# Moving scans, bias additions, sums of squares and a sample's additions to other places in the written order of a hybrid decoder step

## The chip, the cores and the metric

The kernel runs on the 8 cores of one Trainium2 chip. Every core works on its own share and none waits for another. The metric is the time on the device of the slowest core, in microseconds (us). TensorE is called PE in the rows, its weight loads PEld, VectorE DVE, ScalarE ACT, GpSimd POOL and SyncE SP.

## The reference

One trunk layer of a decoder, for a prompt of 1024 tokens and for 8 samples of 8 new tokens with 4096 past ones:

```
mod = silu(c) @ w_ada + b_ada                      # shift, scale, gate
h = rms_norm(x, norm_w) * (1 + scale) + shift
qa, fa, ia, ga, za, qb, kb, vb, zb = split(h @ w_in)      # nine sections of 512 columns
# group A: gated linear recurrence, 4 heads of 128
logf = log(lb + (1 - lb) * sigmoid(fa)); k_in = (1 - lb) * sigmoid(-fa)
S = decay-weighted sum of k_in x ia; o = q against S; rms_norm(o * sigmoid(ga)) * silu(za)
# group B: differential attention, 4 heads, QK norm, relative bias, paged cache for the samples
a = softmax(q0 k0 + bias) - lam * softmax(q1 k1 + bias); rms_norm(a @ v) * silu(zb)
y = x + gate * (concat(y_a, y_b) @ w_out)
```

Everything is in 32-bit floats. The large products are made of three products each, with the operands split into a high part (rounded to PE's faster 32-bit format) and a rest.

## The kernel before

**Tiling.** A core owns 128 prompt tokens and one sample (8 tokens); the other 896 prompt tokens (`PRE`) it also projects, for keys, values and the recurrence. The list `UNITS` holds 92 projection units, each about 2 to 4 us of PE: `own` (one 128-column block of a section for the core's 136 tokens), `tok` (128 tokens by 256 columns of values), `pre` (keys of the 896 tokens), `all` (forget gates FA, four heads by three thirds of the 1032 tokens), `early` and `late` (output projection). Units write three PSUM banks in turn (`proj`); a unit waits until the one three before it was copied out (`release`).

**The order.** `schedule()` writes one list, `STEPS`, by hand: behind each unit it puts the smaller steps with `put(unit, ...)`. Each of PE, DVE and ACT walks the same list and carries out its own part of every step, in that order, and semaphores tie the parts. So a step's place in the list is its place in three queues. SP walks the list of loads in the order in which PE will use them; its four raw slots come free when the user of the load four before is done (for a split: when `split_ok` and, for values, `vx_used` have come). POOL issues the gathers of the cache pages.

**The steps that are touched**, with the unit numbers that the list gives:

- `xb_sq`, `xb_sum`: ACT squares the second part of x (8 blocks of 128x384), DVE adds them up. PE's sum over them (L1532) was made in `xb_sum(7)`, behind unit 7; `xb_rs` (ACT, unit 8) takes the root.
- `qk_sq`, `qk_sum`, `qk_norm`: squares (L880), PE's sums (L1526) and norm of the own queries (0) and keys (1). Sum 1 stood behind unit 11, ahead of `score(0)`.
- `turn_keys(c)`: DVE turns two gathered key pages of 128x1024 into `KTs` (L1195) once `score(c-1)` has read it. `score(c)`: PE's 32 small products (L1560), which wait for `transposed` and, from c = 2, for `biased` of two before. `add_bias(c)`: DVE adds the bias to the scores (L1182). `h_split` fills the own columns of `hT` (L836, L1078). Score 2 stands behind unit 14, score 3 behind unit 15.
- `vx_mm`, `vx_sum(n)`: PE makes the sample's values from the raw weights (L1520), ACT copies them (L874), DVE adds three partial rows (L1120). 0 is for VB, 1 for IA; 1 uses the PSUM bank `W[:, 4]`, which `b_sum` and `b_out` use before it and `ends_turn` behind it.
- `split(r)`: ACT rounds a weight block (L813), DVE takes the rest (L1114). Splits 12 to 15 are for IA, from unit 60 on.
- `b_out` (unit 50): ACT's Ln and Exp for the norm of group B (L750, L751, semaphore `brs_ok`), then DVE's multiplications (L1291 to L1293).
- `f_scan(h)` (units 50, 53, 56, 59): ACT switches its table and takes the logarithm (L948), DVE scans (L1303 to L1305), ACT takes Exp (L951), DVE multiplies (L1308). `f_turn(h)`: PE turns the result (L1677).
- `ends`, `ends_turn`, `lev_d(0)`: the decays at the end of the chunk (DVE L1317 to L1321, ACT L959 to L962), their turn on PE in two parts, four for the prompt (L1684) and four for the sample (L1688), and the first level's differences (DVE L1338, ACT L971, L972).

Three waits of PE (L1517, L1681 and L1682, L1686) are part of the working:

```
# vx_mm, for split 12:      if VX.index(r) == 4: pe.wait_ge(s["brs_ok"], 1)
# ends_turn, first part:    pe.wait_ge(s["end_m"], 1); pe.wait_ge(s["gate_ok"], 1)
# ends_turn, second part:   pe.wait_ge(s["vx_ok"], 4)
```

Of the kernel before, what the change touches and what calls it, by code (L numbers as in the profile page):

```python
# [28 lines left out]
KT_N = DM // P  # L29
# [39 lines left out]
XB = PRE - XA  # L69
# [100 lines left out]
def first_unit(sec, kind):  # L170
    return next(i for i, u in enumerate(UNITS) if u[1] == sec and u[0] == kind)


def schedule():

    steps, after = [], {}

    def put(unit, *what):
        after.setdefault(unit, []).extend(what)

    q0, kb = first_unit(QB, "own"), first_unit(KB, "own")
    va = UNITS.index(("tok", VB, 1, 0))
    vr, k0, z0 = va + 4, first_unit(KB, "pre"), first_unit(ZA, "own")
    pre = [i for i, u in enumerate(UNITS) if u[0] == "pre"]

    def pieces(unit, start, end, last):

        for n in range(start, end):
            put(unit, ("h_val", n), ("h_hi", n))
            if n > last[0]:  # L190
                put(unit, ("h_lo", n - 1))
        if end == last[1]:
            put(unit, ("h_lo", end - 1))

    a, b, c = (0, 8), (8, 16), (16, 24)
    pieces(-1, 0, 4, a)
    put(q0, ("split", 0))
    pieces(q0, 4, 6, a)
    put(q0 + 1, ("split", 1))
    pieces(q0 + 1, 6, 8, a)  # L200
    put(q0 + 2, ("vx_mm", 0))
    put(q0 + 3, ("vx_mm", 1))
    pieces(q0 + 3, 8, 10, b)
    pieces(kb, 10, 16, b)
    put(kb + 1, ("split", 2), ("qk_sq", 0))
    put(kb + 2, ("split", 3), ("qk_sum", 0))
    put(kb + 2, ("vx_mm", 2))
    put(kb + 4, ("vx_mm", 3))
    put(va + 2, ("vx_sum", 0))
    for k in range(KT_N):  # L210
        put(kb + 1 + k // 3, ("xb_sq", k), ("xb_sum", k))
    put(kb + 3, ("qk_norm", 0))
    put(kb + 4, ("xb_rs", 0), ("turn_keys", 0))
    pieces(kb + 5, 16, 19, c)
    pieces(kb + 6, 19, 21, c)
    put(kb + 6, ("qk_sq", 1))
    put(kb + 7, ("qk_sum", 1))
    pieces(kb + 7, 21, 22, c)
    pieces(va, 22, 24, c)
    put(va, ("qk_norm", 1))  # L220
    put(va + 2, ("h_split", 0))
    score_at = [kb + 7, va + 1, va + 2, va + 3, vr, vr + 1, vr + 2, vr + 3, vr + 4]
    for c in range(NCH + 1):
        u = score_at[c]
        put(u, ("score", c))
        put(u, ("turn_keys", c + 1))
        if c:
            put(u, ("add_bias", c - 1))
    put(score_at[NCH], ("add_bias", NCH), ("s_max", 0))
    put(k0, ("s_turn", 0), ("s_turn", 1))  # L230
    put(k0 + 1, ("s_value", 0), ("s_value", 1), ("s_turn", 2), ("s_turn", 3))
    put(k0 + 2, ("s_value", 2))
    put(k0 + 3, ("s_value", 3), ("s_turn", 4), ("s_turn", 5))
    put(k0 + 4, ("s_value", 4))
    put(k0 + 5, ("s_value", 5), ("s_turn", 6), ("s_turn", 7))
    put(k0 + 6, ("s_value", 6), ("s_value", 7), ("s_turn", NCH))
    put(k0 + 7, ("s_value", NCH), ("s_out", 0))
    for n in range(2 * H):
        put(pre[n], ("key_sq", n))
        put(pre[n] + 1, ("key_sum", n))  # L240
    put(k0 + 7, ("a_score", 0))
    put(k0 + 8, ("s_sel", 0), ("a_score", 1))
    put(k0 + 9, ("a_score", 2), ("a_soft", 0))
    put(k0 + 10, ("a_turn", 0), ("a_score", 3))
    put(z0, ("a_turn", 1), ("a_score", 4), ("a_soft", 1))
    put(z0 + 1, ("a_value", 0), ("a_score", 5))
    put(z0 + 3, ("a_turn", 2))
    put(z0 + 4, ("a_turn", 3))
    put(z0 + 5, ("a_value", 1), ("a_score", 6), ("a_soft", 2))
    put(z0 + 7, ("a_turn", 4), ("a_score", 7))  # L250
    put(z0 + 8, ("a_turn", 5))
    put(z0 + 9, ("a_value", 2), ("a_soft", 3))
    put(z0 + 12, ("a_turn", 6))
    put(z0 + 13, ("a_turn", 7))
    put(z0 + 15, ("a_value", 3))
    f0, i0 = first_unit(FA, "all"), first_unit(IA, "tok")
    put(f0, ("z_gates", 0))
    put(f0 + 1, ("b_sq", 0))
    put(f0 + 2, ("b_sum", 0), ("b_out", 0))
    for h in range(H):  # L260
        put(f0 + 3 * h + 2, ("f_scan", h))
        put(f0 + 3 * h + 4 + h // 3, ("f_turn", h))
    for k in range(KT_N):
        put(f0 + 1 + k, ("gate_mm", k))
    put(f0 + KT_N + 1, ("gate_mod", 0))
    put(f0 + KT_N + 3, ("gate_turn", 0))
    put(i0, ("vx_sum", 1))
    put(i0, ("ends", 0))
    put(i0 + 2, ("ends_turn", 0))
    for n in range(len(LEVELS)):  # L270
        put(i0 + 1 + n, ("lev_d", n))
        put(i0 + 2 + n, ("lev_m", n))
        put(i0 + 3 + n, ("lev_p", n))
    n = i0 + 3 + len(LEVELS)
    put(n, ("diag", 0))
    put(n + 1, ("window", 0))
    put(i0 + NT + 1, ("s_start", 0))
    put(n + 2, ("o", 0))
    put(n + 3, ("o_sum", 0))
    put(n + 4, ("y", 0))  # L280
    e0 = i0 + 2 * (NT + 1)
    put(e0, ("s_start", 1))
    put(e0 + 1, ("o", 1))
    put(e0 + 3, ("o_sum", 1), ("y", 1))
    put(e0 + KT_N - 1, ("state", 0))
    split = 4
    steps += [("h_own", 0)] + after.pop(-1)
    for i, unit in enumerate(UNITS):
        steps.append(("unit", i))
        while split < len(HEAVY) and LAST[split - WS] <= i:  # L290
            steps.append(("split", split))
            if HEAVY[split][0] == IA:
                put(i + 1, ("vx_mm", split))
            split += 1
        steps += after.pop(i, [])
    assert not after, after
    return steps


STEPS = schedule()  # L300


# [27 lines left out]
def program(nc, stack, a, outs):  # L330
# [5 lines left out]
    def sem(name):  # L336
        return stack.enter_context(nc.semaphore(name))
# [14 lines left out]
    ident, ones, blk = cst[:, C_ID:C_ID + P], cst[:, C_ONE:C_ONE + P], cst[:, C_BLK:C_BLK + P]  # L352
# [61 lines left out]
    sqb = [region[:, PRE + XB * j:PRE + XB * (j + 1)] for j in range(SQB)]  # L414
# [35 lines left out]
    W = stack.enter_context(nc.psum_tensor("work", [P, 5, 512], F32))  # L450
# [21 lines left out]
    s = {n: sem(n) for n in names.split()}  # L472
# [262 lines left out]
    def _(act):  # L735
# [67 lines left out]
        def xb_rs(_):  # L803
            act.wait_ge(s["sq_used"], 2)
            rsqrt(rsx[:, XA:PRE], W[:, 0, 0:XB], DM, s["rsx_ok"])
# [9 lines left out]
        def h_own(_):  # L815
            act.wait_ge(s["amp_ok"], 1)
            for k in range(OWN_D, KT_N):
                act_fn(hO[:, k, 0:OWN], hO[:, k, 0:OWN], ACT.Identity, bias=shf[:, k, 0:1],
                       scale=amp[:, k, 0:1]).then_inc(s["ho_act"], 1)
            act.wait_ge(s["ho_dve"], 1)  # L820
            act_fn(hs, hO[:, :, OWN:OS], ACT.Copy).then_inc(s["ho_act"], 1)
# [11 lines left out]
        def h_split(_):  # L833
            act.wait_ge(s["ho_dve"], OWN_D)
            act.wait_ge(s["ho_act"], KT_N - OWN_D)
            act_fn(hT[:, :, 0, PRE:NPOS], hO[:, :, :], ACT.Copy).then_inc(s["hown_hi"], 1)  # L836
# [556 lines left out]
    def _(pe):  # L1393
        mm, turn = nc.tensor.matmul, nc.tensor.transpose
# [3 lines left out]
        for l in range(N_ADA):  # L1398
            k = l // 2
            pe.wait_ge(*slot(l))  # L1400
            if l % 2:

                for c in range(4):
                    ins = mm(W[32 * c:32 * c + 32, 2, :], silu_c[:, k, :],  # L1404
                             raw[:, (l - 1 + c // 2) % RAW, (c % 2) * SEC:(c % 2 + 1) * SEC],
                             start=(k == 0), stop=(k == KT_N - 1))
# [10 lines left out]
            if l in (9, 11, 13):  # L1417

                pe.wait_ge(hot_in, 64)
                for c in range(l - 9, min(l - 7, TCH)):  # L1420
                    w = min(512, NTAB - 512 * c)
                    if c >= 3:
# [3 lines left out]
                       stop=True).then_inc(s["tab_t"], 1)  # L1426
# [99 lines left out]
                ins = mm(to[:, j, :], left, pairs(of)[:, j, :], start=True, stop=True)  # L1526
            ins.then_inc(done, 1)

        def xb_sum(k):
            if k == KT_N - 1:  # L1530
                pe.wait_ge(s["sq_added"], 2 * (KT_N - 1))
                mm(W[:, 0, 0:XB], ones, sqb[0], start=True, stop=True).then_inc(s["sq_used"], 1)  # L1532

        def qk_sum(j):
            pe.wait_ge(cst_in, 32)
# [222 lines left out]
        def state(_):  # L1758
            pe.wait_ge(s["ors_ok"], 2)
            for h in range(H):  # L1760
# [2 lines left out]
                ins = mm(W[:, 1, hs], KDs[0:QS, h, :], vx[0:QS, hs], start=True, stop=True)  # L1763
            ins.then_inc(s["ds_done"], 1)

        part = {f.__name__: f for f in (unit, xb_sum, vx_mm, qk_sum, score, s_turn, s_value, s_sel, gate_mm, gate_turn, key_sum,
                                        a_score, a_turn, a_value, b_sum, f_turn, ends_turn, lev_p, diag, s_start, o,
                                        o_sum, state)}
        for step, n in STEPS:
# [109 lines left out]
```

## Time and profile before

| | |
|---|---|
| time, median of 3 runs | 424.39 us (421.01 to 427.64) |
| the profiled execution | 416.49 us, span 414.7 us on its slowest core (core 0) |
| spans of the 8 cores | 402.4 to 414.7 us |
| busy: PE / PEld / DVE / ACT / POOL | 360.9 / 309.5 / 176.0 / 141.8 / 54.2 us (87 / 75 / 42 / 34 / 13 %) |
| chain that ended last | PE 68 %, DMA 10 %, DVE 9 %, ACT 5 %, issue 4 % |
| moved | 66.70 MB, mean 161 GB/s |

PE is busy nearly all the time from 50 us on. What an edit of the order can change is PE's idle stretches, and the stretches behind them in which its clock is granted at the lower of its two levels (1.2 instead of 2.4 GHz). All times below are those of core 0 unless another is named.

### The profile page before, as it was taken

The page shows a single profiled execution, that of the slowest core. Times are in us where ns is not written, and L with a number is a line of the kernel's source. Part 1 is how long each engine was busy: PE and PEld are TensorE (multiplying, and loading weights), DVE is VectorE, ACT ScalarE, POOL GpSimd, SP SyncE. Part 2 cuts the span into 40 slices and gives each one's busy share as a digit, 9 for nine tenths or more (in the row PEclk, how much of TensorE's full clock was granted, in tenths as well). Part 3 has the DMA queues.
Part 4 walks back from the last instruction along what each step waited for, and adds up shares of the span by engine and source line. Part 5 has one row for each costly group of instructions (what it writes and reads, how often), then busy time and mean ns, then how long its engine had stood idle before and what let it go on. Part 6 is the DMA issues. An engine that isn't in the chain of part 4 may idle for free.

```text
span 414.7 us, 7593 instructions; the slowest of 8 cores (402.4 to 414.7 us)
## 1 busy us (share of the span) xinstructions
PE 360.9 (87%) x3192; PEld 309.5 (75%) x3192; DVE 176.0 (42%) x416; ACT 141.8 (34%) x271; POOL 54.2 (13%) x67
## 2 busy tenths in 40 slices
PE   1064879779979899999999999998999879999996
PEld 0030268678868798887679889987889769999995
DVE  0123468577886512152376240045533864221014
ACT  2221335534410223241643332464575452111110
POOL 0000000731431408610133000000000000000001
PEclk9995559689999999999999999999999969999999
DMA  6997789999355638781326567315231000030163
GB/s 147 245 264 267 226 298 291 314 274 337 113 196 155 213 145 290 225 307 70 104 62 201 171 203 198 108 52 201 91 128 38 2 2 2 3 131 2 39 200 120
DMA packets 21842, 66.70 MB, mean 161 GB/s; under 512 B 4576, under 2 KB 5794, under 8 KB 21808
## 3 DMA queue, kind: packets, MB, share of 16 engines
q1 hardware_dynamic: 15344, 45.03, 34.7%
q0 software_dynamic: 5824, 21.04, 15.4%
q8 instruction: 25, 0.41, 0.4%
q10 hardware_dynamic: 640, 0.15, 0.2%
q14 instruction: 9, 0.07, 0.1%
HBM read 63.48 MB, written 2.72 MB: 160 GB/s over the span
## 4 chain that ended last, share of the span: by engine, by line
PE 68%; DMA 10%; DVE 9%; ACT 5%; issue 4%; SPq 2%; DVEq 0%; ACTq 0%; PEldq 0%
DMA raw<-w_ada 8%; PE proj L1478 7%; PE proj L1504 7%; PE proj L1496 7%; PE proj L1505 6%; PE proj L1506 6%; PE proj L1497 6%; PE proj L1498 6%; PE proj L1448 3%; DMA raw<-w_in 3%; PE work L1560 2%; PE work L1404 2%; PE work L1595 2%; PE work L1736 2%; PE work L1659 1%
## 5 line engine op out<-in xcount | busy, mean ns | idle before, releaser
L1496 PE MATMUL proj<-Wh,hT 128*128 128x256 f32 x256 | 76.5, 299 | 0.0
L1497 PE MATMUL proj<-Wl,hT 128*128 128x256 f32 x256 | 72.7, 284 | 0.3 <-issue 0.3
L1498 PE MATMUL proj<-Wh,hT 128*128 128x256 f32 x256 | 72.6, 283 | 0.0
L1478 PE MATMUL proj<-hO,raw 128*128 128x136 f32 x384 | 53.8, 302 | 5.0 <-DMA raw<-w_in 3.6
L1478 PEld LDWEIGHTS proj<-hO,raw 128*128 128x128 f32 x384 | 51.2, 209 | 8.2 <-issue 7.5
L1504 PE MATMUL proj<-hT,Wh 128*128 128x344 f32 (+2 forms) x160 | 56.2, 351 | 0.0
L1505 PE MATMUL proj<-hT,Wh 128*128 128x344 f32 (+2 forms) x160 | 54.2, 339 | 0.1
L1506 PE MATMUL proj<-hT,Wl 128*128 128x344 f32 (+2 forms) x160 | 54.0, 338 | 0.0
L1496 PEld LDWEIGHTS proj<-Wh,hT 128*128 128x128 f32 x256 | 49.1, 192 | 3.1 <-issue 2.5
L1497 PEld LDWEIGHTS proj<-Wl,hT 128*128 128x128 f32 x256 | 49.2, 192 | 1.1 <-issue 1.0
L1498 PEld LDWEIGHTS proj<-Wh,hT 128*128 128x128 f32 x256 | 49.0, 192 | 0.0
L1404 PE MATMUL work<-raw,small 128*32 128x512 f32 x64 | 14.3, 980 | 28.3 <-DMA raw<-w_ada 28.3
L858 ACT ACTIVATE region<-proj 128x256 f32<-128x256 f32 x32 | 12.2, 380 | 74.3 <-PE proj L1498 61.9
L1504 PEld LDWEIGHTS proj<-hT,Wh 128*128 128x128 f32 x160 | 30.0, 188 | 6.2 <-issue 4.6
L1506 PEld LDWEIGHTS proj<-hT,Wl 128*128 128x128 f32 x160 | 30.1, 188 | 1.6 <-issue 0.3
L1505 PEld LDWEIGHTS proj<-hT,Wh 128*128 128x128 f32 x160 | 30.1, 188 | 1.4
L1114 DVE TENSOR_TENSOR Wl<-raw,Wh 128x1024 fp32r<-128x1024 f32 x13 | 15.7, 1223 | 33.6 <-ACT Wh L813 31.5
L1404 PEld LDWEIGHTS work<-raw,small 128*32 128x32 f32 x64 | 1.7, 132 | 36.0 <-issue 24.7
L730 POOL DMA_DIRECT2D sp<-region x1 | 0.6, 574 | 183.0 <-DVE region L1381 183.0
L1195 DVE STREAM_TRANSPOSE region<-region 128x1024 uint32<-128x1024 uint32 x16 | 18.9, 1222 | 8.1 <-PE work L1560 8.1
L657 POOL DMA_INDIRECT region<-cache_k,idx x16 | 15.7, 982 | 29.9 <-DVE region L1195 23.7
L744 ACT ACT_TABLE_LOAD x10 | 12.8, 1283 | 18.5 <-PE work L1677 7.0
(240 smaller groups left out, 530.6 us busy)
## 6 DMA issues: line engine op xcount, KB each, us to landing
raw<-w_in SPq DMA_DIRECT2D x37, 512.0 KB, 4.9
raw<-w_ada SPq DMA_DIRECT2D x24, 512.0 KB, 5.9
raw<-w_out SPq DMA_DIRECT2D x8, 384.0 KB, 3.7
region<-x_first SPq DMA_DIRECT2D x4, 512.0 KB, 15.3
region<-up_scratch POOLq DMA_DIRECT2D x4, 448.0 KB
region<-w_in SPq DMA_DIRECT2D x3, 512.0 KB, 6.0
region<-x_second SPq DMA_DIRECT2D x4, 384.0 KB, 8.7
raw<-w_out SPq DMA_DIRECT2D x2, 512.0 KB, 4.6
```

The costliest lines, as they stand in the source:

```text
L657: pool.indirect_dma_start(out=key_slot(n), out_offset=None, in_=cache_k, in_offset=bass.IndirectOffsetOnAxis(ap=idx_k[:, n:n + 1], axis=0) ...
L744: nc.scalar.preload_act_table_set(name)
L1114: tt(Wl[:, r % WS, :], weights_in(r)[0], Wh[:, r % WS, :].bitcast(F32), ALU.subtract).then_inc(s["split_ok"], 1)
L1195: nc.vector.transpose(KTs[:, (n % 2) * 2 * SEC:(n % 2 + 1) * 2 * SEC].bitcast(U32), key_slot(n).bitcast(U32)).then_inc(s["transposed"], 1)
L1404: ins = mm(W[32 * c:32 * c + 32, 2, :], silu_c[:, k, :], raw[:, (l - 1 + c // 2) % RAW, (c % 2) * SEC:(c % 2 + 1) * SEC], start=(k == 0), ...
L1478: ins = mm(bank[:, 0:OS], w[:, k * P:(k + 1) * P], hO[:, k, :], start=(k == 0), stop=(k == KT_N - 1))
L1496: mm(out, hT[:, k, 0, tok], wh, start=(k == 0), stop=False)
L1497: mm(out, hT[:, k, 0, tok], wl, start=False, stop=False)
L1498: ins = mm(out, hT[:, k, 1, tok], wh, start=False, stop=(k == KT_N - 1))
L1504: mm(bank[:, 0:c1 - c0], wh, hT[:, k, 0, c0:c1], start=(k == 0), stop=False)
L1505: mm(bank[:, 0:c1 - c0], wh, hT[:, k, 1, c0:c1], start=False, stop=False)
L1506: ins = mm(bank[:, 0:c1 - c0], wl, hT[:, k, 0, c0:c1], start=False, stop=(k == KT_N - 1))
```

## The change

No operation is added or removed; steps stand elsewhere in the list. PE's product of `xb_sum(7)` becomes a step `xb_mm` of its own, behind unit 8 and its `vx_mm(3)`. `qk_sq(1)` goes ahead of the pieces of hT behind unit 10, `qk_sum(1)` from behind unit 11 to behind unit 12. `add_bias(c-1)` goes ahead of `turn_keys(c+1)`. `vx_sum(0)` goes from unit 14 to unit 15, behind the key turn; `vx_sum(1)` from unit 60 to unit 62, between `f_turn(3)` and `ends_turn`. `f_scan(h)` goes from behind `split` (and for head 0 from behind `b_sum` and `b_out`) to directly behind its unit.

```diff
-    put(va + 2, ("vx_sum", 0))
-    put(kb + 4, ("xb_rs", 0), ("turn_keys", 0))
+    put(kb + 4, ("xb_mm", 0), ("xb_rs", 0), ("turn_keys", 0))
     pieces(kb + 5, 16, 19, c)
+    put(kb + 6, ("qk_sq", 1))
     pieces(kb + 6, 19, 21, c)
-    put(kb + 6, ("qk_sq", 1))
-    put(kb + 7, ("qk_sum", 1))
     pieces(kb + 7, 21, 22, c)
+    put(va, ("qk_sum", 1))
...
         put(u, ("score", c))
-        put(u, ("turn_keys", c + 1))
         if c:
             put(u, ("add_bias", c - 1))
+        put(u, ("turn_keys", c + 1))
+    put(va + 3, ("vx_sum", 0))
...
-        put(f0 + 3 * h + 2, ("f_scan", h))
...
-    put(i0, ("vx_sum", 1))
     put(i0, ("ends", 0))
+    put(i0 + 2, ("vx_sum", 1))
     put(i0 + 2, ("ends_turn", 0))
...
         steps.append(("unit", i))
+        if unit[0] == "all" and unit[3] == 2:
+            steps.append(("f_scan", unit[2]))
         while split < len(HEAVY) and LAST[split - WS] <= i:
             steps.append(("split", split))
...
-        def xb_sum(k):
-            if k == KT_N - 1:
-                pe.wait_ge(s["sq_added"], 2 * (KT_N - 1))
-                mm(W[:, 0, 0:XB], ones, sqb[0], start=True, stop=True).then_inc(s["sq_used"], 1)
+        def xb_mm(_):
+            pe.wait_ge(s["sq_added"], 2 * (KT_N - 1))
+            mm(W[:, 0, 0:XB], ones, sqb[0], start=True, stop=True).then_inc(s["sq_used"], 1)
```

## Rows read from the trace of the kernel before

**Rows 1.** Spans and mean granted clock of the cores.
```profile
core 0: 414.7 us, clock 0.946
```

**Rows 2.** Timeline of PE: start us, us, engine, line, tiles, count, [idle before <-releaser].
```profile
86.97 0.92 PE L1532 MATMUL work<-region,cst 128*128 128x384 f32 x2 [2.14 <-DVE region L1011]
...
100.53 1.16 PE L1526 MATMUL work<-region,cst 128*128 128x272 f32 x4 [0.83 <-issue]
...
113.23 1.08 PE L1560 MATMUL work<-region 128*32 128x128 f32 x32 [0.62 <-DVE small L1182]
...
119.83 1.08 PE L1560 MATMUL work<-region 128*32 128x128 f32 x32 [2.49 <-DVE small L1182]
...
285.64 0.98 PE L1677 MATMUL work<-cst,region 128*128 128x128 f32 x7 [1.49 <-DVE region L1308]
...
334.62 1.11 PE L1684 MATMUL work<-cst,region 128*128 128x128 f32 x4 [4.53 <-DVE region L1321]
```

**Rows 3.** The clock: the page's 40 slices; PE's timeline; two stretches, cores 1 and 0.
```profile
PEclk9995559689999999999999999999999969999999
...
75.67 3.96 PE L1478 MATMUL proj<-hO,raw 128*128 128x136 f32 x16 [3.60 <-DMA raw<-w_in]
...
94.84 2.02 PE L1478 MATMUL proj<-hO,raw 128*128 128x136 f32 x16
...
109.90:114.00 4.10, 4.10 (x46) 3.73 (x47) 2.76 (x6) 0.00 (x0) 1.54 (x3) 0.59 0.83 250
...
334.60:340.20 5.60, 5.58 (x26) 5.25 (x27) 4.10 (x14) 2.71 (x7) 0.00 (x0) 0.50 0.01 3
```

**Rows 4.** Timeline of DVE, 85 to 116 us.
```profile
85.70 1.22 DVE L1011 TENSOR_TENSOR region<-region 128x384 f32<-128x384 f32 x2 [1.75 <-ACT region L801]
...
95.96 0.62 DVE L1105 SCALAR_TENSOR_TENSOR hT<-region,small,hT 128x384 fp32r<-128x384 f32 x1 [0.75 <-issue]
...
102.83 2.37 DVE L1195 STREAM_TRANSPOSE region<-region 128x1024 uint32<-128x1024 uint32 x2 [2.02 <-PE work L1560]
...
113.54 2.13 DVE L1120 TENSOR_TENSOR region<-work,region 8x512 f32<-8x512 f32 x3 [0.45 <-ACT region L874]
```

**Rows 5.** Timelines of ACT, DVE and PE around unit 50, 274 to 286 us.
```profile
274.43 1.06 ACT L813 ACTIVATE Wh<-raw 128x1024 fp32r<-128x1024 f32 x1
275.51 1.28 ACT L744 ACT_TABLE_LOAD   x1
276.80 0.71 ACT L750 ACTIVATE region<-work,small 128x544 f32<-128x544 f32 x1
...
278.11 1.24 ACT L948 ACTIVATE region<-region,small 128x1032 f32<-128x1032 f32 x1
283.51 0.95 ACT L951 ACTIVATE region<-region 128x896 f32<-128x896 f32 x1 [4.16 <-DVE region L1305]
...
281.41 2.07 DVE L1305 TENSOR_TENSOR_SCAN region<-negm,region 128x896 f32<-128x896 f32 x1
...
279.55 0.62 PE L1520 MATMUL work<-raw,small 128*8 128x128 f32 x16
```

**Rows 6.** Timelines of ACT, DVE and PE around units 60 to 62.
```profile
327.84 0.57 ACT L874 ACTIVATE region<-work 8x512 f32<-8x512 f32 x1
...
336.31 0.59 ACT L955 ACTIVATE region<-work 128x512 f32<-128x512 f32 x1
...
334.48 0.89 DVE L1338 TENSOR_TENSOR region<-region 128x128 f32<-128x128 f32 x4
...
335.53 0.85 PE L1688 MATMUL work<-cst,region 128*8 128x128 f32 x3
```

**Rows 7.** The load of gate_mm(7) on SP, its use on PE, and landing of raw loads (275:312).
```profile
297.62 0.50 SPq L568 DMA_DIRECT2D raw<-w_ada  x1
...
305.94 0.64 PE L1609 MATMUL work<-raw,small 128*32 128x256 f32 x8
...
DMA to landing us min/median/max: 3.3/4.7/6.9
```

More of the change, by code:

```diff
@@ L1764, in state @@
             ins.then_inc(s["ds_done"], 1)
-        part = {f.__name__: f for f in (unit, xb_sum, vx_mm, qk_sum, score, s_turn, s_value, s_sel, gate_mm, gate_turn, key_sum,
+        part = {f.__name__: f for f in (unit, xb_mm, vx_mm, qk_sum, score, s_turn, s_value, s_sel, gate_mm, gate_turn, key_sum,
                                         a_score, a_turn, a_value, b_sum, f_turn, ends_turn, lev_p, diag, s_start, o,
```

## The prediction

> **What bounds the kernel now.** I read the spans first: the slowest core takes 414.7 us [rows 1], and PE works nearly all of it behind 50 us. So I read the timeline of PE for its idle stretches. Behind unit 7 these of core 0 matter [rows 2]: 2.14 us ahead of the sum over the squares of x, 0.83 us ahead of the key norm's sum, 0.62 and 2.49 us ahead of scores 2 and 3, 1.49 us ahead of `f_turn(0)`, 4.53 us ahead of `ends_turn`. Scores wait for DVE, the last two for the end of a long chain through ACT and DVE. Together 12.1 us. Idle time also costs behind itself: sixteen products of `own` took 3.96 us after an idle stretch of 3.60 us and 2.02 us elsewhere [rows 3]; that is 1.9 us for one fall to the 1.2 GHz level. The slices of core 0 show such falls behind the 2.14 us (the digit 8) and behind the 4.53 us (the digit 6; 0.50 for 5.6 us), none behind 2.49 and 1.49 us; core 1 fell behind its stretch that ends at 109.9 us, to 0.59 [rows 3]. So a stretch of 2.1 to 2.5 us can go either way, 1.49 did not bring one, 3.60 and 4.53 did. PE is the one engine whose time counts; the change moves waits about, and each part is worked out by what PE meets first in its queue.
>
> **Part A, units 7 to 20.** The squares are added up at 85.70 + 1.22 = 86.92 us [rows 4]. PE, which stood idle from 84.8 us, now runs unit 8 (2.0 us at the full clock, as at 94.84 [rows 3]) and `vx_mm(3)` (0.6) first and finds the sum's operand ready, so 2.14 us and the 1.9 us of half clock behind it go; `qk_sum(1)` moved behind unit 12 takes the 0.83 us. PE would reach score 2 at 113.23 - 0.62 - 2.14 - 1.9 - 0.83 = 107.7 us. DVE does not come as far forward. Its queue from 87 us is full but for 0.75 us (0.55 of it because ACT was held by unit 9, which now ends earlier) and 2.02 us ahead of `turn_keys(1)`, for score 0 [rows 4]. Both go: 2.6 us. `add_bias(0)`, some 0.5 us, now stands ahead of `turn_keys(2)`, which ended just ahead of 112.6 us. So score 2 has its keys at 112.6 - 2.6 + 0.5 = 110.5 us: 2.7 us earlier than 113.23, with a **new idle stretch** of 2.8 us on PE. Between scores 2 and 3 `vx_sum(0)`, 2.13 us [rows 4], is gone from DVE's queue; `h_split` (1.2), `add_bias(1)` (0.5) and two turns (2.3) fit into the unit, and the 2.49 us go. `vx_sum(0)` then delays `turn_keys(5)`, about 0.25 us at score 5, against 0.2 and 0.5 us idle there before: even. Sum -5.2 us. Cover if it is gone: gathers, see the second rival.
> The clock behind the new 2.8 us: bounds 0 (as behind core 0's 2.49 us) and +1.9. I take +1.9, since it is longer than a stretch that already brought a fall on core 1. Part A: -3.3.
>
> **Part B, unit 50.** `f_scan(0)` was behind split 12 and `b_out`; now ahead. ACT is free of unit 50's sigmoids at 274.5. New order: table 1.28, Ln of 1.24 from 275.9 to 277.1, DVE's short scans 0.4 and the long one 2.07 to 279.6, Exp 0.95 to 280.6, then the split 1.06 to 281.6, then `b_out`'s Ln 0.71 and Exp to 282.9 [rows 5]. The multiplication behind Exp (1.09) ends at 281.7, so `f_turn(0)` no longer waits: -1.49. But `brs_ok`, which came at about 278.2, now comes at 282.9, and PE's `vx_mm(12)` waits for it, because `b_out` reads the PSUM bank that it writes. PE is there at 279.6 [rows 5]. **New wait 3.3 us**; behind it in PE's queue stand unit 52 and all the rest. +3.3 - 1.5 = +1.8. `b_out`'s multiplications on DVE end at 284.9, hidden: their first reader is the output projection. The clock: 0 to +1.9; 3.3 is nearest to the 3.60 that brought a fall; I take +1.9. The splits' halves themselves cost nothing: splits 12 and 13 are first read by unit 60. The cover is there too for heads 1 to 3, where `f_turn` did not wait: 0.
> A load hangs on it, though. SP may refill the slot of split 13 only behind `split_ok`, which for head 1 comes about 6 us later in relation to PE: 302.3 in place of 296.2 us. Behind it in SP's queue stand the state and the load for `gate_mm(7)`, issued at 297.62 before and at about 303.2 now; PE uses it at 305.94 [rows 7] + 1.8 = 307.8 us, 4.6 us later. Loads there land in 3.3 to 6.9, median 4.7 us [rows 7]: a wait of 0 to 2.3, I take 0.2 with part of the clock's 1.9 as more slack.
> By the Trainium skill (DMA: Bandwidth & Descriptors, the part on issuing engines that are not separate DMA queues) transfers in flight share the same 16 engines. By that the load would be stretched by those beside it towards the 6.9 us, and the sum below would be 2.1 us higher; no row here tells the two apart.
>
> **Part C, units 59 to 62.** The scan of head 3 now precedes split 15: its chain is shorter by 1.06 and 1.09 or so, less the split's DVE half (1.2) that now stands between the multiplication and `ends`. Step by step, from ACT's last sigmoid at 320.7: table, Ln, scans, Exp to 326.7, multiplication to 327.9, split's rest to 329.0, `ends` straight behind, since `vx_sum(1)` (2.13, as the one in [rows 4]) is gone: `end_m` at 332.75 instead of 334.6 [rows 2], 1.87 earlier. PE does the first four turns. The second part waits for `vx_ok` = 4, and that is now late: DVE does `lev_d(0)` 0.89, ACT its two Exp (0.75) and unit 62's copy (0.3), `f_turn`'s copy 0.59, the copy of the sample's values 0.57 [rows 6] and then DVE the three additions 2.13. From 332.7: 333.5, 334.2, 334.5, 335.0, 335.5, 337.65. Before it started at 335.53 [rows 6]. **+2.1 us.** PE idles 2.65 and then 4.0 us in place of 4.53. The clock falls in both, once; unit 63 pays in both: 0 (bounds -1.9 if the first turns keep it up, +1). What follows (the levels) has some 3 us of slack before PE reads it.
>
> **Sum** for core 0: -5.2 + 1.9 + 1.8 + 1.9 + 0.2 + 2.1 = +2.7 us. The profiled execution took 416.49 us; the median of the runs shown is 424.39, 7.9 above. I add the sum to the median: 427.1 us, that is 0.6% slower, nothing that can be told from no change: a measurement of this kernel tells about 2% (8.5 us), no less.
>
> **Rivals.**
> 1. The same waits but no fall of the clock at the new stretches (for it: 2.49 us left core 0's clock up [rows 3]; against: 3.60 and 4.53 did not): 2.7 - 3.8 = -1.1, 423.3 us. With one of two falls 425.2. This is part of my own case, in two states.
> 2. Slower, by the gathers. `turn_keys(1)` begins at about 100.2 in place of 102.83 us. It needs two gathered pages, 1 MB, that nothing had to hurry for. If they land later than 100.2 us, DVE does not come forward, 2.6 us of part A are lost, and the idle stretch at score 2 is 5.4 us: +5.3, 429.7 us. For it: the gathers share the DMA engines with SP's loads of weights and bias. Against: in [rows 4] DVE was kept by PE and ACT there, by no gather. It decides from the moment at which the second page lands behind 101.4 us, when the second turn is due.
> 3. Faster: the two new waits do not bind. If `vx_mm(12)` and the second part of `ends_turn` found their semaphores set, there would be -5.2 at A, -1.5 at B, -4.0 at C (1.87 and 2.13) and 1.9 for the clock at C: -12.6, 411.8 us, 3% faster. For it: each moved step does shorten the chain that the releaser names. Against: ACT's and DVE's queues, above.
> 4. That the change does nothing: the order of the queues does change, so PE's stretch at 86.97 has to go.
>
> **Chances.** My case with rival 1: 0.74 (both falls 0.4, one 0.25, none 0.09). Rival 2: 0.1. Rival 3: 0.06. The rest, 0.1, is for stretches that I did not see, on either side. Range: from -4.4 (no falls and all of C's clock returned) to +7.6 us (rival 2 with the late load), 420 to 432 us; the runs of before lie 3 us to each side of their median already. Faster by over 2% (under 415.9): 0.07. Within: 0.87. Slower (over 432.9): 0.06.
>
> **What would show it.** In the profile after: no idle stretch ahead of L1532; `f_turn(0)` without a wait; PE idle ahead of L1520 in unit 51 with ACT's L751 as releaser, 3.3 us; ahead of score 2 some 2.8 us, for DVE's L1195; two stretches at units 62: ahead of L1684 (2.65) and ahead of L1688 (4.0, DVE L1120). From unit 20 to 49 all times of core 0 some 3.3 to 5.4 us earlier. The prediction is wrong if L1520 or L1688 does not wait, if DVE's turns wait for a gather, or if `gate_mm(7)` waits over 1 us.

## The result, and the profile after

The changed kernel takes 423.97 us (median of 20 runs, 419.70 to 431.35), the kernel before, in 20 runs beside it, 420.0 us. The ratio is 1.0091 [1.0066, 1.0115]: **0.9% slower**, 3.8 us. That is less than the 2% below which this kernel counts as unchanged, but with this many runs the interval excludes zero. The profiled execution took 421.35 us, that of before 416.49. Ratios and intervals, here and below, go by the runs in which neither half of the chip was held at a lower clock; of e4 these are only two. The forecast was 427.1 us, +2.7 us upon a level of 424.39 us; that level, a median of three runs, was itself 4.4 us above the median of twenty.

The page of the changed kernel, of its slowest core (core 3): span and busy times, the granted clock in 40 slices, the chain that ended last, and the spans of two cores.

```profile
span 419.5 us, 7593 instructions; the slowest of 8 cores (410.6 to 419.5 us)
PE 363.3 (87%) x3192; PEld 311.3 (74%) x3192; DVE 176.4 (42%) x416; ACT 142.0 (34%) x271; POOL 54.8 (13%) x67
PEclk9986569899999699999999999989999959999999
PE 58%; DVE 15%; DMA 11%; ACT 7%; issue 5%; SPq 2%; another core or an unknown queue 1%; DVEq 0%; PEldq 0%; ACTq 0%
core 0: 410.6 us, clock 0.958
core 3: 419.5 us, clock 0.939
```

The busy times are those of before within about 2.5 us, as they should be: no operation was added or removed. The chain tells more: PE's share fell from 68% to 58%, and DVE's rose from 9% to 15%. PE waits for DVE and ACT in more places that decide.

The totals of a core are a poor guide here. Core 0 alone is 4.1 us *shorter* than in the profiled execution of before [rows 1], while the kernel is slower; the landing of the first loads and the stretch between score 6 and `f_turn(0)` (150 to 155 us on the eight cores before, 155 to 160 after, with the 3 to 4 us of unit 50 in it) move each core by several us. So I compare stages between two instructions of PE, on all eight cores.

| stage, on PE | before, 8 cores | after, 8 cores | change |
|---|---|---|---|
| `qk_sum(0)` to score 6 | 52.7 to 54.0 | 48.9 to 51.1 | -2.8 (of the means) |
| `b_sum` to `f_turn(0)` | 12.1 on all | 15.2 to 16.4 | +3.1 to +4.3 |
| wait ahead of `gate_mm(7)` | 0 | 1.03 to 3.15 | +1.0 to +3.2 |
| `f_turn(1)` to `f_turn(2)`, with that wait in it | 14.5 on all | 15.5 to 19.9 | +1.0 to +5.4 |
| start of `ends_turn` to PE's end | 75.6 to 76.2 | 79.5 to 81.0 | +4.1, less 1.95 that it starts earlier: +2.1 |

PE's timeline of the changed kernel, core 3 (columns as in [rows 2]), its idle stretches in the stages that were changed:

```profile
83.87 0.91 PE L1532 MATMUL work<-region,cst 128*128 128x384 f32 x2 [0.58 <-DVE region L1012]
107.35 1.08 PE L1560 MATMUL work<-region 128*32 128x128 f32 x32 [2.47 <-DVE region L1196]
281.03 1.04 PE L1521 MATMUL work<-raw,small 128*8 128x128 f32 x16 [3.27 <-ACT region L752]
308.67 0.64 PE L1609 MATMUL work<-raw,small 128*32 128x256 f32 x8 [1.54 <-DMA raw<-w_ada]
335.20 1.07 PE L1684 MATMUL work<-cst,region 128*128 128x128 f32 x4 [2.57 <-DVE region L1322]
340.15 1.01 PE L1688 MATMUL work<-cst,region 128*8 128x128 f32 x4 [3.88 <-DVE region L1121]
```

What [rows 2] showed is gone: 2.14 us ahead of L1532 became 0.58, the 1.49 us ahead of `f_turn(0)` are no more, and 2.49 us ahead of score 3 became 0.97 (nothing on the other seven cores). In their place stand 3.27 us ahead of `vx_mm(12)`, 1.54 us for a load, and 2.57 and 3.88 us in place of one stretch of 4.53 us. The releasers are the ones that the queues' order names: L752 is the Exp of `b_out`, L1121 the sample's additions.

Why PE waits at unit 50 is seen on ACT; timeline of ACT, core 3 of the changed kernel, with the lines of [rows 5] in their new order:

```profile
272.61 1.28 ACT L745 ACT_TABLE_LOAD   x1
273.90 1.25 ACT L949 ACTIVATE region<-region,small 128x1032 f32<-128x1032 f32 x1
277.70 0.95 ACT L952 ACTIVATE region<-region 128x896 f32<-128x896 f32 x1 [2.55 <-DVE region L1306]
278.56 1.04 ACT L814 ACTIVATE Wh<-raw 128x1024 fp32r<-128x1024 f32 x1
279.50 0.69 ACT L751 ACTIVATE region<-work,small 128x544 f32<-128x544 f32 x1
280.23 0.66 ACT L752 ACTIVATE region<-region 128x544 f32<-128x544 f32 x1
```

ACT now stands 2.55 us idle for DVE's scan with the split and `b_out` queued behind it. Exp of `b_out` ends at 280.89 us and PE starts at 281.03. Before, the wait for the scan was as idle (4.16 us in [rows 5]) but nothing that PE wanted was behind it.

The half clock of PE; windows of core 3 (from:to us, length, busy time and count of PE, PEld, DVE, ACT and POOL, granted clock, DMA share, GB/s): the idle stretch, what follows it, and what follows the stretch ahead of L1688.

```profile
277.70:281.00 3.30, 0.07 (x4) 0.00 (x0) 2.31 (x3) 3.15 (x4) 0.00 (x0) 0.95 0.00 0
281.00:285.00 4.00, 3.97 (x29) 3.48 (x30) 1.85 (x3) 0.00 (x0) 0.00 (x0) 0.61 0.48 145
340.10:345.00 4.90, 4.85 (x23) 4.59 (x24) 2.99 (x10) 0.74 (x2) 0.00 (x0) 0.50 0.01 2
```

The mean granted clock of the 4.00 us behind the stretch is 0.61, so most of them ran at the lower level; the first sixteen products, 0.62 us elsewhere, took 1.04 us. The same sign stands in all eight cores' stages (15.2 to 16.4 us, where a stage without a fall would take 12.1 + 3.3 - 1.5 = 13.9 us).

### The profile page after: what moved, and what is told of

It is laid out like the page before. It is cut to its first block, busy times and chain, and to the rows that moved or that the text cites. A ratio compares the mean times of both kernels' runs of the same rounds, so it can differ in the third digit from the quotient of the medians.

```text
span 419.5 us, 7593 instructions; the slowest of 8 cores (410.6 to 419.5 us)
## 1 busy us (share of the span) xinstructions
PE 363.3 (87%) x3192; PEld 311.3 (74%) x3192; DVE 176.4 (42%) x416; ACT 142.0 (34%) x271; POOL 54.8 (13%) x67
## 4 chain that ended last, share of the span: by engine, by line
PE 58%; DVE 15%; DMA 11%; ACT 7%; issue 5%; SPq 2%; another core or an unknown queue 1%; DVEq 0%; PEldq 0%; ACTq 0%
DMA raw<-w_ada 8%; PE proj L1505 6%; PE proj L1479 6%; PE proj L1506 5%; PE proj L1507 5%; PE proj L1497 5%; PE proj L1499 5%; PE proj L1498 4%; DVE region L1196 3%; PE proj L1449 3%; DMA raw<-w_in 3%; PE work L1405 2%; PE work L1595 2%; PE work L1736 2%; DVE region L1268 2%
## 5 line engine op out<-in xcount | busy, mean ns | idle before, releaser
L1505 PE MATMUL proj<-hT,Wh 128*128 128x344 f32 (+2 forms) x160 | 57.9, 362 | 0.0
L1479 PE MATMUL proj<-hO,raw 128*128 128x136 f32 x384 | 52.4, 297 | 4.4 <-DMA raw<-w_in 3.0
L1506 PE MATMUL proj<-hT,Wh 128*128 128x344 f32 (+2 forms) x160 | 55.4, 347 | 0.0
L1507 PE MATMUL proj<-hT,Wl 128*128 128x344 f32 (+2 forms) x160 | 55.3, 346 | 0.0
L1479 PEld LDWEIGHTS proj<-hO,raw 128*128 128x128 f32 x384 | 49.9, 205 | 7.3 <-issue 6.9
L859 ACT ACTIVATE region<-proj 128x256 f32<-128x256 f32 x32 | 12.1, 379 | 71.4 <-PE proj L1499 66.3
L1505 PEld LDWEIGHTS proj<-hT,Wh 128*128 128x128 f32 x160 | 31.1, 194 | 6.6 <-issue 4.8
L1405 PE MATMUL work<-raw,small 128*32 128x512 f32 x64 | 14.2, 974 | 24.6 <-DMA raw<-w_ada 24.6
L1506 PEld LDWEIGHTS proj<-hT,Wh 128*128 128x128 f32 x160 | 31.2, 195 | 1.6
L1507 PEld LDWEIGHTS proj<-hT,Wl 128*128 128x128 f32 x160 | 31.0, 194 | 1.6
```

Of the source, the lines that this page charges most:

```text
L1405: ins = mm(W[32 * c:32 * c + 32, 2, :], silu_c[:, k, :], raw[:, (l - 1 + c // 2) % RAW, (c % 2) * SEC:(c % 2 + 1) * SEC], start=(k == 0), ...
L1479: ins = mm(bank[:, 0:OS], w[:, k * P:(k + 1) * P], hO[:, k, :], start=(k == 0), stop=(k == KT_N - 1))
L1505: mm(bank[:, 0:c1 - c0], wh, hT[:, k, 0, c0:c1], start=(k == 0), stop=False)
L1506: mm(bank[:, 0:c1 - c0], wh, hT[:, k, 1, c0:c1], start=False, stop=False)
L1507: ins = mm(bank[:, 0:c1 - c0], wl, hT[:, k, 0, c0:c1], start=False, stop=(k == KT_N - 1))
```

## The experiments

My theory: three moves, each of which shortens the chain that its releaser names, lengthen another one, because the displaced step feeds a semaphore that PE meets earlier. The rivals were that the gain of the first part is illusory, that one of the two later parts alone decides, or that the waits are real but have slack elsewhere. Each run is compared with runs of the kernel before on the same chip, whose medians were 419.41 us for e1 to e4, 418.55 for e5 to e8, and 419.82 for e9 to e11. Line numbers shift by a few where an edit adds lines.

### e1: units 7 to 20 alone

```diff
# the changed kernel, with f_scan and vx_sum(1) where they were
-        if unit[0] == "all" and unit[3] == 2:
-            steps.append(("f_scan", unit[2]))
+        put(f0 + 3 * h + 2, ("f_scan", h))
-    put(i0, ("ends", 0))
-    put(i0 + 2, ("vx_sum", 1))
+    put(i0, ("vx_sum", 1))
+    put(i0, ("ends", 0))
```

> The kernel before with part A of the change alone (sum over squares behind unit 8, key sum behind unit 12, bias additions ahead of key turns, the sample's first additions behind unit 15). My theory: the waits at units 7 to 15 shrink, one of about 2.5 to 3.8 us stays ahead of score 2, and everything behind is as before: 2.5 to 3.5 us faster. Rival, the gathers: DVE waits for pages, 0 to 1 us faster. Rival, that part A is what made the change slower: 0 to 3 us slower.

Measured 415.41 us, ratio 0.9899 [0.9834, 0.9963], 4.2 us faster. PE of core 0 meets the old waits at the old sizes:

```profile
279.38 0.88 PE L1676 MATMUL work<-cst,region 128*128 128x128 f32 x6 [1.50 <-DVE region L1308]
328.35 0.66 PE L1683 MATMUL work<-cst,region 128*128 128x128 f32 x4 [4.53 <-DVE region L1321]
```

So the first part is a true gain that reaches the end; its size, above the 2.5 to 3.5 us that I expected, is loosely known: the interval, -1.6 to -7.0, holds both the -2.8 that the stages of the whole change give and the forecast's -3.3. The rest of the change gives it all back and more, if the parts add up.

### e2: the four scans alone

```diff
# the kernel before, with
-        put(f0 + 3 * h + 2, ("f_scan", h))
         steps.append(("unit", i))
+        if unit[0] == "all" and unit[3] == 2:
+            steps.append(("f_scan", unit[2]))
```

> The kernel before with all four scans of the forget gates ahead of their splits and nothing else. My theory: PE waits 3.3 us for the norm of group B ahead of vx_mm(12) in place of 1.5 us ahead of f_turn(0), half clock behind it (1.3 us), gate_mm(7) waits 1 to 3 us for its load, and ends_turn is as late as before, since DVE's half of split 15 takes the place of what was saved: 4 to 6 us slower. Rival, that the chain to f_turn is what counts: 1.5 to 3 us faster.

Measured 425.79 us, ratio 1.0164 [1.0101, 1.0226], 6.9 us slower (interval 4.2 to 9.5): above the 4 to 6 us that I expected, with those inside the interval. PE's timeline, core 0:

```profile
279.36 0.62 PE L1521 MATMUL work<-raw,small 128*8 128x128 f32 x16 [3.26 <-ACT region L752]
305.93 0.64 PE L1610 MATMUL work<-raw,small 128*32 128x256 f32 x8 [1.81 <-DMA raw<-w_ada]
334.62 1.12 PE L1685 MATMUL work<-cst,region 128*128 128x128 f32 x4 [4.73 <-DVE region L1322]
```

Three things stand there. The new wait is 3.26 us on this core and 3.26 to 3.28 on every other. The load for `gate_mm(7)` is late, by 0.93 to 2.44 us over the cores. And the wait ahead of `ends_turn` did not shrink (4.73 against 4.53 us). Nor does the scan of head 3 help once `vx_sum(1)` is out of the way: the wait is 2.57 us with it ahead (the whole change, and e4) and 2.37 us with it in its old place (e3, next). The scans are the costly part.

### e3: the sample's additions alone

```diff
# the kernel before, with
-    put(i0, ("vx_sum", 1))
     put(i0, ("ends", 0))
+    put(i0 + 2, ("vx_sum", 1))
     put(i0 + 2, ("ends_turn", 0))
```

> The kernel before with vx_sum(1) moved from unit 60 to unit 62 and nothing else. My theory: the first turns of ends_turn start 2.1 us earlier, the second part starts 4.9 us behind the first in place of 0.9, so 1.5 to 2.5 us slower. Rival, that PE has slack there: 1.5 to 2 us faster.

Measured 421.02 us, ratio 1.0065 [1.0025, 1.0105], 2.7 us slower, a little above the 1.5 to 2.5 us expected. PE's timeline, core 0:

```profile
321.45 0.66 PE L1684 MATMUL work<-cst,region 128*128 128x128 f32 x4 [2.37 <-DVE region L1321]
326.40 1.01 PE L1688 MATMUL work<-cst,region 128*8 128x128 f32 x4 [4.29 <-DVE region L1120]
```

The first turns wait 2.16 us less than before, and the second part waits 4.29 us for the additions: 2.1 us more idle time in all, with no gain behind it. The three parts by themselves sum to -4.2 + 6.9 + 2.7 = +5.4 us, the whole measured +3.8; the intervals are wide enough for that.

### e4: the whole change, scans of heads 0 to 2 taken back

```diff
# the changed kernel, with
-        if unit[0] == "all" and unit[3] == 2:
+        if unit[0] == "all" and unit[3] == 2 and unit[2] == 3:
             steps.append(("f_scan", unit[2]))
+        if h < 3:
+            put(f0 + 3 * h + 2, ("f_scan", h))
```

> The changed kernel with the scans of heads 0, 1 and 2 back behind their splits and behind the norm of group B; head 3 stays ahead. My theory: no wait at vx_mm(12), 1.5 us at f_turn(0), gate_mm(7) finds its load, the two waits of ends_turn stay (2.6 and 4 us): 3.5 to 6 us faster than the changed kernel, 0 to 2 us faster than the kernel before. Rival, that late loads have another cause: gate_mm(7) still waits over 1 us.

Measured 415.63 us (six runs, 414.58 to 424.92), against 419.41 before: about 3.8 us shorter by medians, where the whole change is 3.8 us longer. The two runs that can be compared took 415.57 and 417.25 us, so there is no interval and the size is uncertain. I had expected 0 to 2 us faster than before and 3.5 to 6 us faster than the changed kernel; by medians both gains are larger. In its trace neither `vx_mm(12)` nor `gate_mm(7)` waits, `f_turn(0)` waits its 1.49 us again, and the two waits of `ends_turn` are those of the whole change (2.57 and 3.83 to 4.30 us). What the scans of heads 0 to 2 cost is some 7 to 8 us, by medians alone; e5 and e6, with intervals, sum to 7.7 us.

### e5 and e6: the scan of head 0 alone, the scan of head 1 alone

```diff
# the kernel before; e5, and for e6 head 1 in place of 0
-        put(f0 + 3 * h + 2, ("f_scan", h))
+        if h:
+            put(f0 + 3 * h + 2, ("f_scan", h))
+        if unit[0] == "all" and unit[3] == 2 and unit[2] == 0:
+            steps.append(("f_scan", unit[2]))
```

> The kernel before with the scan of head 0 alone ahead of split 12 and of the norm of group B. My theory: PE waits 3.3 us ahead of vx_mm(12), falls to half clock behind it (about 1.3 us), the 1.5 us ahead of f_turn(0) go, gate_mm(7) finds its load: 2.5 to 3.5 us slower. Rival, that the wait is hidden by slack behind it: 0 to 1 us.

> The kernel before with the scan of head 1 alone ahead of split 13. My theory: no wait of PE goes or comes but the one ahead of gate_mm(7), whose load SP may issue only when split 13 is done: 1 to 3 us of wait, with half clock behind it on some cores, 1.5 to 3.5 us slower. PE is 1.8 us earlier there than with head 0 moved as well, so the wait is no shorter than in the second experiment. Rival, that the load is late because of head 0: no wait, 0 us.

e5 measured 423.5 us, ratio 1.0105 [1.007, 1.014], +4.4 us, above what I expected. e6 measured 421.86 us, 1.0079 [1.0038, 1.012], +3.3 us. The two places are separate: in e5 PE waits 3.26 to 3.27 us at `vx_mm(12)` and never at `gate_mm(7)`; in e6 nothing at `vx_mm(12)`, `f_turn(0)` its 1.49 us, and at `gate_mm(7)` this (PE, core 3):

```profile
305.93 0.64 PE L1612 MATMUL work<-raw,small 128*32 128x256 f32 x8 [0.93 <-DMA raw<-w_ada]
```

and 1.14 to 1.97 us on cores 4 to 7, 1.87 to 3.04 us on cores 0 to 2. So a step that touches no DMA delays one, and the load is late without the scan of head 0. By the order of the queues: ACT's half of split 13 comes later, with it `split_ok`, with that the slot on SP, and `gate_mm(7)`'s load stands behind it (SP's queue of the changed kernel is shown further on). Heads 2 and 3 were not tried alone.

e5 also shows the price of an idle stretch twice. Two cores, the same 3.26 or 3.27 us ahead of the same products; windows of the 4.4 us behind it, first core 0, then core 3 (columns as above):

```profile
275.60:280.00 4.40, 4.40 (x40) 4.18 (x41) 1.79 (x3) 0.00 (x0) 0.00 (x0) 1.00 0.64 223
287.10:291.50 4.40, 4.39 (x28) 3.88 (x29) 1.84 (x3) 0.00 (x0) 0.00 (x0) 0.50 0.49 162
```

Core 0 was granted its full clock and did 40 matmuls, core 3 half of it and 28. The stage from `b_sum` to `f_turn(0)` took 13.9 us on the four cores without the fall, which is 12.1 + 3.3 - 1.5, and 15.4 to 16.6 us on the four with it. A fall costs 1.5 to 2.7 us here.

### e9: the wait of e5 filled with work

```diff
# e5, in vx_mm, ahead of the wait for brs_ok
+                pe.wait_ge(s["a_biased"], 2 * H)
+                for _ in range(15):
+                    mm(W[:, 1, :], Wh[:, HEAVY.index((FA, 1)) % WS, 0:P], hT[:, 0, 0, 0:512], start=True, stop=True)
                 pe.wait_ge(s["brs_ok"], 1)
```

> The fifth experiment (scan of head 0 alone ahead) with 15 more products of 128x512 on PE, which nobody reads, ahead of the wait for the norm of group B: they fill its 3.3 us. If half the loss of the fifth experiment is the clock, PE's idle stretch falls under 0.5 us, the clock stays up in unit 52 and the run is 1 to 2 us faster than the fifth experiment, that is 2 to 3.5 us slower than before. If it is the waiting time alone, it is as slow as the fifth, 4.4 us slower than before.

Measured 421.54 us, ratio 1.0066 [1.002, 1.0112]: +2.8 us against e5's +4.4, on another chip. The two intervals overlap, so the times alone do not prove it. The traces of the stage say more: it takes 14.2 us on all eight cores, PE is not idle there and its clock stays up (core 5, window over the added products):

```profile
280.00:284.00 4.00, 4.00 (x31) 2.92 (x27) 2.97 (x4) 3.17 (x4) 0.00 (x0) 1.00 0.00 0
```

The wait, or the work in its place, is then 14.2 - 12.1 = 2.1 us of loss, the gain at `f_turn(0)` counted in. In e5 the stage loses 1.8 us on the cores without the fall and 3.3 to 4.5 us on those with it; the latter agrees with the +4.4 us of the slowest core. That fits both terms of the forecast's part B, 1.8 us of waiting and 1.9 us of clock, the second only where the clock falls.

### e7: the end mended

```diff
# the kernel before, with vx_sum(1) directly behind ends, and the sample's turns as a step
     put(i0, ("ends", 0))
+    put(i0, ("vx_sum", 1))
     put(i0 + 2, ("ends_turn", 0))
+    put(i0 + 3, ("ends_rest", 0))
...
             ins.then_inc(s["end_t"], 1)
+
+        def ends_rest(_):
             pe.wait_ge(s["vx_ok"], 4)
```

> The kernel before with vx_sum(1) directly behind ends and the sample's four turns of ends_turn a step of their own behind unit 63. My theory: the first turns start 2.1 us earlier (a wait of 2.4 us), nothing waits in the second part, unit 63 follows at once: 3 to 5 us faster, the more so where the shorter wait leaves the clock up. Rival, that the levels behind (L1344 on DVE) are then late and take it back: 0 to 2 us faster, with a wait of PE ahead of the levels' products.

Measured 416.05 us, ratio 0.9932 [0.9901, 0.9963]: 2.8 us faster, just short of the 3 to 5 us that I expected. PE's timeline, core 3:

```profile
332.02 0.66 PE L1685 MATMUL work<-cst,region 128*128 128x128 f32 x4 [2.38 <-DVE region L1322]
335.34 0.60 PE L1691 MATMUL work<-cst,region 128*8 128x128 f32 x4
336.55 0.62 PE L1722 MATMUL work<-region 128*64 128x64 f32 x7 [0.61 <-DVE region L1345]
```

The first wait is the 2.37 us of e3, and the sample's turns wait for nothing, since unit 63 runs ahead of them. The 2.2 us saved are the move's aim, reached without its price. A small new wait of 0.6 us shows at the first level's product. The clock still falls behind the 2.38 us on core 0 (0.62 for 332 to 336 us); the stretch from the first turns to the sample's takes 3.3 us on cores 2 and 3, where it stays up, and 4.7 to 4.9 us on the other six. That may be why the gain is short of the expected one.

### e8: all of it mended

```diff
# the changed kernel with e7's end; heads 1 and 2 scanned where they were
-    put(va, ("qk_norm", 1))
+    put(va + 4, ("qk_norm", 1))
-    put(f0 + 2, ("b_sum", 0), ("b_out", 0))
+        if i == f0 + 2:                       # ahead of split 12
+            steps += [("b_sum", 0), ("b_out", 0), ("f_scan", 0)]
...
# f_scan(3): split 15 inside it, on ACT between the logarithm and Exp,
# on DVE between the scan and the multiplication
+            if h == H - 1:
+                split(len(HEAVY) - 1, True)
```

> Part A with the key norm behind unit 16 in place of unit 12; head 0's scan behind the norm of group B and ahead of split 12; heads 1 and 2 as before; split 15 inside head 3's scan (ACT's half between Ln and Exp, DVE's between the scan and the multiplication); the end as in the seventh experiment. My theory: the wait ahead of score 2 falls under 1 us, f_turn(0) waits about 0.5 us, ends_turn about 1.5 us without a fall of the clock: 10 to 13 us faster than before, 2.4 to 3.1%. Rival, that the slack runs out elsewhere: the gain is that of part A and the end, 6 to 9 us.

Measured 408.77 us (406.86 to 409.29), ratio 0.9739 [0.9677, 0.9802]: **2.6% faster than the kernel before**, 10.9 us, within the 10 to 13 us that I expected. (Ahead of score 2 I had expected less than 1 us; cores 4 to 7 wait 1.17 to 1.45 us.) PE's timeline, core 0:

```profile
275.20 0.98 PE L1687 MATMUL work<-cst,region 128*128 128x128 f32 x7 [0.64 <-DVE region L1319]
281.25 0.64 PE L1619 MATMUL work<-raw,small 128*32 128x256 f32 x8 [0.52 <-DMA raw<-w_ada]
321.68 0.66 PE L1694 MATMUL work<-cst,region 128*128 128x128 f32 x4 [1.45 <-DVE region L1332]
```

`b_out` ahead of the scan keeps `vx_mm(12)` free, and `f_turn(0)` waits 0.64 in place of 1.49 us. The split nested in the pauses of the scan brings the wait ahead of `ends_turn` from 4.53 to 1.45 us; the slices of the page, of the slowest core (core 3), show no half clock behind it. A load that e8 makes late costs 0.48 to 2.33 us ahead of a `gate_mm` on seven cores. The row of the clock:

```profile
PEclk9995669699999899999999999999999999999998
```

### e10 and e11: which of e8's edits count

```diff
# e10: e8 with b_sum, b_out and f_scan(0) where the kernel before has them
# e11: e8 with qk_norm(1) where the changed kernel has it
-    put(va + 4, ("qk_norm", 1))
+    put(va, ("qk_norm", 1))
```

> The eighth experiment with unit 50 as in the kernel before (split 12, sums, norm, scan 0). My theory: the wait ahead of gate_mm(4), 0.5 to 2.3 us in the eighth, was SP held by split 12 and goes; the wait of f_turn(0) is 1.5 in place of 0.64 us: 0 to 1 us faster than the eighth, 11 to 12 us faster than before. Rival: the load is late for want of bandwidth and still waits: 1 us slower than the eighth.

> The eighth experiment with the key norm behind unit 12, where the change has it. My theory: DVE has 2.2 us more ahead of score 2, PE waits 2.5 to 3.8 us there and the clock falls behind it: 2 to 4 us slower than the eighth. Rival: the gathers set the pace, then no difference.

e10 measured 408.99 us, 0.9745 [0.9615, 0.9876], e11 408.95 us, 0.974 [0.9627, 0.9854]. Neither differs from e8 (408.77 us, on another chip). For e10 the trace agrees with the cause I had given: without the shift at unit 50 the small wait of e8 for `gate_mm(4)`'s load is gone, and `f_turn(0)` waits its 1.49 us (1.28 to 1.51 us over the cores): one for the other. For e11 I expected 2 to 4 us slower and **did not find it**. Its trace has the longer waits ahead of score 2 (2.59 to 3.79 us on the eight cores, where e8 has 0.27 to 1.45 us), and its stage from `qk_sum(0)` to score 6 is 2.9 us longer (means 49.9 against 46.9 us), yet the medians differ by 0.2 us. The intervals, some 5 us to each side, cannot exclude 2.9 us, so whether this stage is made good later or only hidden by the spread stays open.

## Why the prediction was right, and where it was not

The sign was right and the size near: +2.7 us forecast, +3.8 us measured [2.8 to 4.8]. PE waits at the places that it named. That the size is so near is partly luck: one term of the sum was far too small, the clock's price came on other cores and at other places than assumed, and the level was off the other way. Two of the signs that were to show it wrong did appear, a wait of over 1 us ahead of `gate_mm(7)` and turns of DVE that wait for a gather. By its steps:

- **Part A.** Waits: 2.14 us gone but for 0 to 0.58; a new one ahead of score 2 of 2.47 to 3.79 us on the eight cores, for 2.8 forecast, with the key turn as releaser. The price of the clock, +1.9, came on six cores and not on cores 1 and 3: 107.30 to 111.00 us of core 3 ran at 1.00 behind 2.47 us, 103.40 to 107.00 us of core 0 at 0.63 behind 3.79 us. Sum -3.3 forecast, -2.8 in the stage (2.5 us on core 0, where I had said 3.3 to 5.4), -4.2 in e1's time.
- **Part B, the wait.** 3.3 us forecast, 3.26 to 3.27 measured on all cores; `f_turn(0)` waits no more. The clock's +1.9 was there on all eight cores of the profiled execution (the stage is 1.3 to 2.5 us above 13.9), on four of eight in e5: right in size, but what decides whether it comes was not found.
- **Part B, the load.** Here **a term failed**: the landing time of one load. I took 0.2 us for `gate_mm(7)` from the median of the landing times, less a slack that I granted for the clock, and named "over 1 us" as what would make the prediction wrong. It waits 1.03 to 3.15 us on the eight cores, above even my upper bound of 2.3 on four of them (2.42 to 3.15 us on cores 4 to 7). On cores 4 and 5 the clock fell behind the wait as well, so that the stretch from `f_turn(1)` to `f_turn(2)` grew by 3.7 and 5.4 us. The reason is in SP's queue of core 3 (issue, engine's queue, line) and in DVE's end of split 13, the release of its slot:

```profile
300.25 1.22 DVE L1115 TENSOR_TENSOR Wl<-raw,Wh 128x1024 fp32r<-128x1024 f32 x1
...
301.54 0.33 SPq L554 DMA_DIRECT2D raw<-w_in  x1
301.91 0.43 SPq L625 DMA_DIRECT2D region<-state  x1
302.38 0.50 SPq L569 DMA_DIRECT2D raw<-w_ada  x1
302.93 0.43 SPq L554 DMA_DIRECT2D raw<-w_in  x1
```

The chain was followed rightly: the slot comes free at 301.47 us, 0.9 us later the load is issued, and PE arrives at 308.67 - 1.54 = 307.13 us, 4.75 us behind the issue, where I had 4.6 us. (More slack from the fallen clock, which I had granted, did not show.) What was mis-sized is the landing, for which I took 4.7 us, the median of all raw loads from 275 to 312 us [rows 7]. The trace of the kernel before has this very load by itself (core 0, instructions of L568 from 296 to 299 us):

```profile
L568 SPq DMA_DIRECT2D raw<-w_ada x1: 504/504/504, 297.6 to 297.6; - x1
DMA to landing us min/median/max: 6.2/6.2/6.2
```

It already took 6.2 us (5.4 to 6.8 us on cores 4 to 7), third of the same four transfers, which there too start within 1.4 us; it was only issued early enough. After the change it takes 6.3 us by its wait on core 3, and 7.9 us on core 7. With the 6.2 us of its own row the term is 6.2 - 4.6 = 1.6 us in place of 0.2, and the sum +4.1, nearer to the +3.8 measured than my +2.7. This row stood in the trace, and I read the row of the group instead. Even it is too short for cores 4 to 7 of the changed kernel, whose loads land after 7.1 to 7.9 us; why they are slower there stays open.

  The Trainium skill (DMA: Bandwidth & Descriptors, "Issuing engines are not separate DMA queues") says that DMAs interleave on the same 16 engines whoever started them. The 6.2 us agree with that; that these transfers slow each other was not tested by a run of its own.

- **Part C.** 2.65 and 4.0 us forecast, 2.57 and 3.84 to 4.30 measured; e3 and e7 show the same. Net +2.1 forecast; the stage's 79.5 to 81.0 us against 75.6 to 76.2, less an earlier start of 1.95 us, give +2.1.
- **The level.** I added the sum to a median of three runs. 20 runs put it at 420.0, so the absolute time was 3.1 us too high although the movement was 1.1 us too small. Two errors of opposite sign lie within the range. The range's lower end was also added up wrongly: without the three falls of the clock and the 0.2 us of the load the sum is 2.7 - 5.7 - 0.2 = -3.2 us, not -4.4.
- **The rivals.** Rival 3 (the waits don't bind) fell with L1521 and L1688. Rival 1 (no falls) is true of no core: cores 1 and 3 were spared the fall at score 2 but had that of unit 50. Rival 2 (the gathers) is true in a small form, one turn earlier than it was argued for. On cores 4 to 7 the second page of `turn_keys(0)` comes late, by 0.38 to 1.14 us; DVE of core 7:

```profile
89.71 1.25 DVE L1196 STREAM_TRANSPOSE region<-region 128x1024 uint32<-128x1024 uint32 x1 [1.14 <-DMA region<-cache_k,idx]
```

  Those four cores wait 3.60 to 3.78 us ahead of score 2, cores 1 to 3, without such a wait, 2.47 to 2.98 us (core 0, also without, 3.79 us). In e1 the two cores with it (0 and 7) wait 3.78 us and the others 2.59 to 3.07 us. The turns behind `turn_keys(0)` wait for no gather, so the large form, +5.3 us, did not come. No run separated the gather from the rest of DVE's queue.

Core by core, the two stretches of the changed kernel (`qk_sum(0)` to score 6, and `b_sum` to PE's end) are longer than the mean of the eight cores before by 2.7 us (core 1) to 8.8 us (core 5), 5.3 us in the mean, for 3.8 us measured [2.8 to 4.8]. This is one profiled execution on each side, and these two differ by 4.9 us. How much of the rest is the chance of the falls, and how much is made up for elsewhere, no run separated.

## What to carry to other kernels

Where several engines walk one written order, a step moved ahead of another is a step of which the other's semaphores come later. So list, for each displaced step, every semaphore that it feeds, those that free a PSUM bank or a slot for a load as well as those of its data, and find the first instruction that waits for each. Put the step by who waits for it first, and fill the pauses inside a chain (here between logarithm and Exp, between scan and multiplication) with the displaced work in place of pushing it whole before or behind. The kernel that was put in order by this list, e8, is 2.6% faster where the change was 0.9% slower. Of its 10.9 us, 4.2 and 2.8 us are those of e1 and e7, each run alone; the rest goes with the filled pause (the wait ahead of `ends_turn` fell from e7's 2.38 to 1.45 us), which was not run alone, as e10 and e11 show no difference for the other two edits. Where a move delays a load, read the landing time of that load, not the median of its group.

## What was not expected of the hardware

The same idle stretch gave two clocks. In e5, 3.26 to 3.27 us of idle time ahead of the same products was followed by the full clock on four cores and by the lower level on the other four, and in the changed kernel by falls on all eight. Nor does the longer stretch always bring the fall: behind the waits for `gate_mm(7)`, core 7 kept its full clock after 3.15 us and core 5 lost it after 2.66 us (windows as above, core 7, then core 5):

```profile
305.60:309.60 4.00, 4.00 (x30) 3.59 (x31) 2.69 (x4) 1.46 (x3) 0.00 (x0) 1.00 0.25 99
304.40:308.40 4.00, 4.00 (x18) 3.19 (x19) 2.48 (x3) 1.46 (x2) 0.00 (x0) 0.50 0.30 114
```

A wait of 2.5 to 3.3 us costs its own length, or that and 1.3 to 2.8 us more; what decides between the two stays open. In e9's trace, work that nobody reads, in the place of the wait, goes with the full clock on all eight cores.
